# Moving the last of the weight-splitting subtractions from GpSimd to VectorE in a two-block transformer kernel

## The edit

GpSimd's loop over the halves is gone, and so is the second semaphore for low parts. VectorE's `split_to` makes the low parts of every half from the ninth on, each by two subtractions of 128 x 1024.

```diff
-VECTOR_FROM = len(L0_SPLIT) + SPLIT_SLOTS
-VECTOR_LO = both_of(["b_q", "b_k", "m_qg0", "b_v"]) + HALVES[VECTOR_FROM:]
+BY_HAND = len(L0_SPLIT) - len(both_of(L0_FILL))
...
         def low_parts(q):
-            mine = HALVES[q // 2] in VECTOR_LO
-            ahead = sum((h in VECTOR_LO) == mine for h in HALVES[:q // 2])
-            return (w_lo_vector if mine else w_lo_ready), 2 * ahead + q % 2 + 1
+            return w_lo_ready, q + 1
...
                 while split[0] < min(n, len(HALVES)):
                     j = split[0]
                     split[0] += 1
-                    if j >= VECTOR_FROM:
+                    if j >= BY_HAND:
                         own_low_parts(HALVES[j])
...
                     V.tensor_tensor(split_part(w_lo, q), raw[:, q % RAW_SLOTS, :], split_part(w_hi, q).bitcast(F32),
-                                    ALU.subtract).then_inc(w_lo_vector, 1)
+                                    ALU.subtract).then_inc(w_lo_ready, 1)
...
-            split = [0]
-
-            def split_to(n):
-
-                while split[0] < min(n, len(HALVES)):
-                    ...
-                    for q in (2 * j, 2 * j + 1):
-                        pool.wait_ge(w_hi_ready, q + 1)
-                        slot_left(pool, j, 1)
-                        lo, full, hi = split_part(w_lo, q), raw[:, q % RAW_SLOTS, :], split_part(w_hi, q)
-                        for c in range(0, QUARTER, LO_COLS):
-                            at = slice(c, c + LO_COLS)
-                            ins = nc.gpsimd.tensor_tensor(lo[:, at], full[:, at], hi[:, at].bitcast(F32), ALU.subtract)
-                        ins.then_inc(w_lo_ready, 1)
-
             link(nc.gpsimd.memset(minus_half[:, :], -0.5))
             for n, (name, width) in enumerate(NORMS):
-                split_to(norm_level[name])
                 mean_ready.wait(pool, name)
```

More of the change, by code:

```diff
@@ L24 @@
 QUARTER = HALF // 2
-LO_COLS = 256
 RAW_SLOTS = 4
@@ L376, in build @@
         w_lo_ready = sem("w_lo_ready")
-        w_lo_vector = sem("w_lo_vector")
         SRC = ([f"x0_{j}" for j in range(4)] + [f"x2_{j}" for j in range(4)] + [f"ret_y{j}" for j in range(4)]
@@ L483, in chunk_read @@
                 proj.read(eng, (name, half))
-        norm_level = {}
         pv_after = {}
@@ L1530, in mean_from @@
                 n = mean_ready.names.index(name)
-                norm_level[name] = split[0]
                 mean_ready.mark(V.tensor_scalar(mean_sq[0:sums.shape[0], n % 2, 0:NORMS[n][1]], sums,
```

## What the kernel has to compute

```python
def first_block(x, mem, ...):
    mem_n = rms_norm(mem, mem_norm)
    x = even_layer(x, mem_n, ...)      # layer 0
    return odd_layer(x, mem_n, ...)    # layer 1

def even_layer(x, mem_n, pos, ...):
    h = rms_norm(x, norm_g)
    a_u, a_v, a_g, b_q, b_k, b_v, b_g, m_q, m_g = split_cols(h @ w_in, EVEN_SPLITS)
    y_a = chunked_sgu(gelu(a_u), gelu(a_v), ...) * silu(a_g)
    y_b = rms_norm(diff_attention(q, k, v, lam), ...) * silu(b_g)
    y_m = memory_attention(m_q, mem_n, ...) * silu(m_g)
    return x + concatenate([y_a, y_b, y_m]) @ w_out

def second_block(x, ...):              # block 2
    h = rms_norm_2(x, norm1_w)
    q, k, v, g_ret, x_lru, y_lru, gate_ret, gate_lru = split(h @ w_in)
    ...                                # retention, recurrence, merge, feed-forward
```

## Where the time went without the edit

| what | before |
|---|---|
| median of 3 executions | 942.85 us (942.73 to 944.76) |
| profiled execution: its time, its span | 941.22 us, 939.4 us |
| TensorE matmuls busy | 897.5 us, 96% |
| VectorE busy | 564.0 us, 60% |
| ScalarE busy | 369.1 us, 39% |
| GpSimd busy | 103.3 us, 11% |
| GpSimd's low parts (L2220), 88 pieces of 128x256 | 64.5 us, 773 ns each |

### Profiler output for the unedited kernel

One profiled execution on the slowest core, in us unless ns is written; L12 is line 12 of the kernel. 1 busy time (PEld: TensorE's weight loads), 2 busy tenths in 40 slices (PEclk: granted clock), 3 DMA queues, 4 the chain that ended last, 5 costly groups with the idle time before them and its releaser, 6 DMA issues.

```text
span 939.4 us, 15308 instructions
## 1 busy us (share of the span) xinstructions
PE 897.5 (96%) x6134; PEld 826.5 (88%) x6134; DVE 564.0 (60%) x1092; ACT 369.1 (39%) x682; POOL 103.3 (11%) x114
## 2 busy tenths in 40 slices
PE   6999998999999989999999999999999999999996
PEld 6998988888888777888999999998988999999995
DVE  4784687432979778712695478742423676666673
ACT  6556554111011244604344874552113344543451
POOL 0249650100011000202200000100000000000000
PEclk9999999999999899999999999999999999999999
DMA  9544314153443611220565263634513356645631
GB/s 366 189 146 136 115 65 171 54 182 132 154 161 119 241 46 46 105 91 22 206 222 179 90 214 133 219 108 179 180 52 128 136 180 201 207 168 188 223 136 45
DMA packets 37782, 139.36 MB, mean 148 GB/s; under 512 B 4304, under 2 KB 4432, under 8 KB 37456
## 3 DMA queue, kind: packets, MB, share of 16 engines
q1 hardware_dynamic: 37424, 136.90, 41.5%
q10 hardware_dynamic: 288, 1.48, 0.4%
HBM read 137.32 MB, written 1.05 MB: 147 GB/s over the span
## 4 chain that ended last, share of the span: by engine, by line
PE 79%; issue 8%; DVE 8%; ACT 3%; POOL 1%; DMA 1%; DVEq 0%; SPq 0%; ACTq 0%; POOLq 0%
PE psum L534 24%; PE psum L535 16%; PE psum L536 16%; PE psum L537 16%; PE psum L609 1%; PE psum L685 1%; PE psum L667 1%; ACT logits L1177 1%; DVE h_rows L1676 1%; PE psum L810 1%; PE psum L678 1%; DVE neg_max L1779 1%; DVE psum L1773 1%; POOL w_lo L2220 1%; DMA rows<-in_mem 1%
## 5 line engine op out<-in xcount | busy, mean ns | idle before, releaser
L534 PE MATMUL psum<-first 128*128 128x256 f32 (+1 forms) x960 | 216.3, 382 | 4.9 <-ACT first L1127 2.2
L1522 DVE TENSOR_TENSOR w_lo<-raw,w_hi 128x1024 fp32r<-128x1024 f32 x146 | 172.1, 1223 | 69.7 <-ACT w_hi L1089 68.8
L534 PEld LDWEIGHTS psum<-first 128*128 128x128 f32 x960 | 178.7, 192 | 30.4 <-ACT first L1127 2.8
L535 PE MATMUL psum<-h_hi,w_hi 128*128 128x256 f32 x704 | 199.7, 284 | 0.6 <-issue 0.6
L536 PE MATMUL psum<-h_lo,w_hi 128*128 128x256 f32 x704 | 199.2, 283 | 0.0
L537 PE MATMUL psum<-h_hi,w_lo 128*128 128x256 f32 x704 | 199.2, 283 | 0.0
L1089 ACT ACTIVATE w_hi<-raw 128x1024 fp32r<-128x1024 f32 x168 | 169.8, 1052 | 60.7 <-PE psum L537 37.4
L535 PEld LDWEIGHTS psum<-h_hi,w_hi 128*128 128x128 f32 x704 | 135.1, 192 | 1.6 <-issue 1.4
L536 PEld LDWEIGHTS psum<-h_lo,w_hi 128*128 128x128 f32 x704 | 135.1, 192 | 0.2
L537 PEld LDWEIGHTS psum<-h_hi,w_lo 128*128 128x128 f32 x704 | 135.1, 192 | 0.0
L535 PE MATMUL psum<-w_hi,h_hi 128*128 128x256 f32 x448 | 129.5, 289 | 0.0
(11 more groups left out here) (265 smaller groups left out, 1051.5 us busy)
## 6 DMA issues: line engine op xcount, KB each, us to landing
raw<-in_blocks SPq DMA_DIRECT2D x168, 512.0 KB, 4.2
first<-in_blocks SPq DMA_DIRECT2D x64, 512.0 KB, 4.4
w_late<-in_blocks SPq DMA_DIRECT2D x20, 512.0 KB, 4.5
early<-in_early SPq DMA_DIRECT2D x1, 1579.0 KB, 16.5
attention<-in_late ACTq DMA_DIRECT2D x1, 1376.0 KB, 5.6
rows<-in_mem SPq DMA_DIRECT2D x2, 512.0 KB, 4.5
x<-in_x SPq DMA_DIRECT2D x1, 1024.0 KB, 8.5
out_x<-h_rows SPq DMA_DIRECT2D x2, 512.0 KB, 2.6
```

The source lines that it names most:

```text
L534: return nc.tensor.matmul(out, lhs[0], rhs[0], start=start, stop=stop, skip_group_check=shared_bank)
L535: nc.tensor.matmul(out, lhs[0], rhs[0], start=start, stop=False, skip_group_check=shared_bank)
L1522: V.tensor_tensor(split_part(w_lo, q), raw[:, q % RAW_SLOTS, :], split_part(w_hi, q).bitcast(F32), ALU.subtract).then_inc(w_lo_vector, 1)
```

## Forecast, written ahead of the run

The prediction took TensorE to bound the kernel as a whole, with the change acting where it waits on VectorE and ScalarE. It summed 942.85 + 3 + 2.6 = 948.4 us, took 948.0 us, and gave 944.3 to 952.0 us as the range.

## Measured

Change in run time: +0.94%.

The changed kernel takes 951.4 us (median of 4 runs, 949.93 to 952.47), the kernel before 942.79 us (median of 4, 940.41 to 944.76). The ratio is 1.0094, with a 95% interval of 1.0075 to 1.0114: 8.6 us slower. The profiled execution took 949.93 us with a span of 948.1 us, against a span of 939.4 us before.

A forecast was written before the change was run, and what follows sets the result against it.

The forecast's parts named there:

- its larger term: Layer 0's attention: low parts moved to VectorE were counted as 3 us added.
- its two terms: Layer 0's attention was to add 3 us, and block 2's entry 2.6 us on the path.
- the side that was forecast: Whole kernel: slower by over 0.2%, given a chance of 0.81.
- the filler's first halves: Layer 0's attention: their low parts were to fall into VectorE's idle time; no separate size given.
- the last four: Layer 0's attention, 102 to 146 us: four halves at 2.45 us add 9.8 us to VectorE, 3 us counted in the end.
- VectorE's balance: Layer 0's attention, 102 to 146 us: 9.8 us of low parts added, 4.5 us back from VectorE's faster operations.
- 5.3 us net: Layer 0's attention: VectorE's added work after relief, partly taken up by idle time, partly made worse by waits; counted as 3 us.
- this order: Layer 0's attention: VectorE waits for ScalarE's high parts ahead of the attention maximum, making the cost worse; no separate size.
- block 2's entry: After layer 1's residual: raw slots come free late, the third half's split delays ScalarE's `h_hi` copies, 2.6 us on the path.
- The way it named to a faster kernel: VectorE's faster operations and idle time swallow layer 0's cost, TensorE gains 4 us there, the entry costs 2.6 us: 941.4 us.

## Afterwards

### Why the prediction was right, with its larger term too small

The main cause of the measured 8.6 us is layer 0's attention, which went from 88.3 to 95.1 us. There VectorE now makes low parts ahead of the maximum of an attention unit's scores, and ScalarE's exponentials and TensorE wait for that maximum. Putting only the low parts of the filler (the eight halves that are multiplied in pieces between the steps of this attention) on VectorE made the kernel 0.61% slower (948.8 against 943.4 us), and putting only its last four there 0.56% (948.9 us). Putting only block 2's three halves there made it 0.24% slower (945.8 us).

The time came out inside the range and on the side that was forecast, but its two terms, 3 and 2.6 us, add up to 5.6 us against the 8.6 us measured.

The prediction said that the filler's first halves would fall into VectorE's idle time. That was right: the last four alone cost as much as all eight, within the intervals.

It said that the last four would add about 3 us in layer 0's attention. The place was right and the size was not. The trace gives 6.8 us there, 88.3 to 95.1 us. VectorE's balance was not what failed. The prediction had 9.8 us added between 102 and 146 us and 4.5 us back because GpSimd's low parts no longer run beside VectorE. The 85 VectorE instructions that ran there in the kernel before add up to 36.2 us, and the same 85 to 31.7 us in the changed kernel, 4.5 us less. The Trainium skill's page "SBUF — State Buffer", section "Who interferes with whom", says that a VectorE instruction with two SBUF inputs contends with a GpSimd instruction that reads SBUF. The trace agrees: the rotary step that reads two tiles and took 0.71 us beside GpSimd's low parts takes 0.29 us in the changed kernel. What failed is the step from 5.3 us net to 3 us: the prediction took idle time to swallow part of the added work, and the stretch grew by more than the whole of it.

Two things were left too small in that term, and they overlap. One is the order. In the changed kernel VectorE makes the two subtractions ahead of a unit's maximum, ScalarE idles 3.9 us for one such maximum, and TensorE's waits between 100 and 160 us go from 3.9 to 7.7 us. With the maximum first from the seventh unit on, and the same work on VectorE, layer 0's attention fell to 91.0 us and the kernel to 948.3 us, so 4.1 of the 6.8 us went with the order. Of these, 2.1 us are shorter waits of TensorE (5.6 us in all). Another 1.7 us are a fall of its clock that did not come, and that the order kept it away is not shown: the wait ahead of it, 1.84 us in the changed kernel, was 1.86 us with the maximum first. The prediction named this order, but gave it no price of its own. It spoke of waiting for ScalarE's high parts. In the trace VectorE waited so for one of the last four halves, 1.6 us, and the other three were ready; the larger part is the subtractions themselves, 2.4 us a half.

The other is TensorE's clock, which the prediction did not have at all. Before, it was granted fully through layer 0. In the changed kernel it fell to a mean of 0.72 over 6 us, to 0.81 over 9 us and to 0.72 over 6 us again, each time after TensorE had waited 1.8 to 1.9 us. Each fall costs 1.7 us. Two are in the attention and so inside the 6.8 us: one of them did not come with the maximum first. The third makes the same 80 matmuls of the output projection take 19.12 instead of 17.43 us; with only the filler's low parts moved they took 17.43 us, so that the change must bring this third fall is not shown. The Trainium skill's page "TensorE: Matmul & The Clock Gate", section "What's actually happening", says that the throttled state is the default and activity releases it. The trace agrees in so far as every fall in layer 0 came after a wait, though a wait of 1.93 us in the same trace was followed by none. In layer 1, whose code is the same, the falls cost 3.4 us less than before in these two traces, and 1.4 us of the loss came back there. This part is not ascribed to the change: falls in layer 1 cost between 3.4 and 8.5 us in the profiled runs of all these kernels.

The prediction said that block 2's entry would cost 2.6 us, because the raw slots come free only after layer 1's residual, the third half lands late, and ScalarE's copies wait behind its split. That was right in mechanism and nearly in size: 2.0 us in the trace, 2.4 us with those three halves moved alone, and ScalarE idle 4.1 us for that load. With the first half's low parts made inside the residual, where VectorE was idle, the wait and the cost were gone (942.1 against 942.7 us, a ratio of 0.9996 with an interval of 0.9983 to 1.0009). The entry then took 9.4 us, less than the 10.3 us of the kernel before, so the late load by itself comes to about 2.9 us, and 0.9 us of that came back with GpSimd's silence.

The way it named to a faster kernel, VectorE's relief swallowing layer 0's cost and TensorE gaining there, did not come about: the relief was there, 4.5 us, but the stretch is a chain of short waits on one another, and the subtractions stood inside it.

Not settled is what decides the falls of the clock one by one. What remains of the attention's loss with the maximum first, 2.7 us, goes together with one fall worth 1.7 us and with 5.6 us of TensorE's waits against 3.9 us before, and was not divided further.

### What to carry to other kernels

Before work moves to a faster engine, look at what stands behind it in that engine's program order: here 2.4 us of work ahead of a value that two other engines wait for cost more than the same 2.4 us behind it, and moved into an idle stretch they cost nothing that was measured. A slow engine that ran ahead may have been keeping a buffer ring moving, so price the reload that now starts late. In a stretch like this attention, where TensorE was busy 82.5 of 88.3 us in a chain of short waits, a longer wait can cost more than its own length: three times the clock fell behind one, 1.7 us each.

### What the runs showed of the hardware that was not expected

The clock's falls are alike: in layer 0 each cost 1.7 us of TensorE at full clock, at a granted clock that went down to half (0.50 in windows of half a microsecond inside each of the three), so 1.2 GHz. A wait alone doesn't fix them. In the changed kernel's attention a wait of 1.93 us at 112.66 us left the clock at 1.00, and one of 1.84 us at 123.50 us was followed by a fall; the same matmuls' wait of 1.86 us in the kernel with the maximum first from the seventh unit on was followed by none. The wait of 1.89 us ahead of the output projection of layer 0 is in both traces, at 165.29 us before and at 171.72 us after. Before, the windows around it show the full clock, after, a fall follows. The windows before the change:

```profile
163.00:166.00 3.00, 1.11 (x10) 0.88 (x9) 2.04 (x9) 0.60 (x1) 0.00 (x0) 1.00 0.64 261
166.00:169.00 3.00, 3.00 (x17) 2.69 (x16) 2.44 (x3) 0.60 (x1) 0.00 (x0) 1.00 0.02 5
```

GpSimd's work was not free for VectorE: 16 of its low parts in layer 0 and six in block 2, 64.5 us of GpSimd, had been costing VectorE's other instructions 9.8 us. Short ones lost most in proportion, such as the rotary step of 0.29 us that took 0.71 us.
